# Router bookkeeping of a mixer and mixture-of-experts kernel in two batches, with a new tap, projection and transpose order in the mixer and a first normalisation on three engines

## The diff under test

Seven things change together. The routing of the first 12 tiles (three chunks) is done on VectorE between the take-outs of the last mixing, and its lists are written by GpSimd then; only the last four tiles are routed after the mixing. In the chunks after the first, the projection tiles of the long convolution come before those of the short one, and VectorE finishes the long convolution before the short one, with other numbers of taps before and during the mixing. The channel mean and variance stand earlier in TensorE's order, and those of the last chunk before the routing transposes of the chunk before it. The input transposes go through six, three or two banks, and the first projection tile of chunks 0 and 1 waits for one 128-column slab at a time. The square-root steps of the convolution's normalisation keep a temporary in PSUM. The first chunk's normalisation goes through PSUM, with the scale on VectorE and the shift on GpSimd for two tiles and on VectorE for two. The waits for the stores of the last rows move from VectorE, ahead of the routing, to GpSimd, ahead of the expert phase.

```diff
-TAPS_FIRST = (4, 14)
-TAPS_EARLY = (0, 0, 0, 14)
-TAPS_MIX = (None, (1, 2, 4, 6, 8, 10, 11, 13), (1, 2, 4, 6, 8, 10, 11, 13), (16, 18, 20, 22, 25, 27, 29, 31))
-TAPS_LN = 6
-MEAN_AT = (None, 9, 7, 5)
-VAR_AT = (None, 11, 10, 7)
-X_FILL = (0, 4, 8, 16)
-R_FILL = (12, 20, 24, 28)
+TAPS_FIRST = (4, 16)
+TAPS_EARLY = (0, 3, 10, 20)
+TAPS_MIX = (None, (4, 5, 7, 8, 10, 11, 12, 13), (10, 11, 12, 14, 15, 16, 17, 18), (21, 23, 25, 27, 29, 31, 31, 31))
+SPLIT = (NC - 1) * TPC
+ROUTED = (slice(0, SPLIT), slice(SPLIT, NT))
+MEAN_AT = (None, 7, 6, 4)
+VAR_AT = (None, 10, 8, 6)
+NORM_AT = (None, 9, 6)
...
-Z_NEXT = Z_POOL + Z_A + Z_B + Z_GATE
-Z_LAST = Z_POOL + Z_GATE + Z_B + Z_A
-Z_ORDER = (Z_FIRST, Z_NEXT, Z_NEXT, Z_LAST)
-FIRST_KIND = ("b", "a", "a", "b")
+Z_NEXT = Z_POOL + Z_B + Z_GATE + Z_A
...
 def z_tile(c, m):
-    return Z_ORDER[c][m]
+    return (Z_FIRST if c == 0 else Z_NEXT)[m]
...
-        return j % 2
+        return X_BANKS[c][j % len(X_BANKS[c])]
...
+    PREFIX, TOTAL = (6, 5), (7, 3)
...
             def x_transposes(c, js):
                 pe.wait_ge(S["h_ready"], (c + 1) * TPC)
-                wait(pe, "z_evac", c * NZ)
-                if c == 1:
-                    pe.wait_ge(S["yc_done"], TP)
+                if c >= 2:
+                    pe.wait_ge(S["z_evac"], c * NZ)
                 for j in js:
-                    ready, free = (("tA_ready", "tA_free"), ("tB_ready", "tB_free"))[j % 2]
-                    wait(pe, free, X_FILL[c] + j // 2)
+                    held = j - len(X_BANKS[c])
+                    if held >= 0:
+                        pe.wait_ge(S["x_low"], c * KD + held + 1)
+                    elif x_bank(c, j) == pool_bank(0, 0) and c == 1:
+                        pe.wait_ge(S["yc_done"], TP)
                     for i in range(TPC):
                         last = T.transpose(psum[x_bank(c, j)][:, i * P:(i + 1) * P], xin[:, i, j * P:(j + 1) * P], ident)
-                    last.then_inc(S[ready], 1)
+                    last.then_inc(S["x_turned"], 1)
...
                 hi, lo, bank = wsp[s][:, 0], wsp[s][:, 1], psum[g % 2][:]
                 for k in range(KD):
+                    if m == 0 and c < 2:
+                        pe.wait_ge(S["x_low"], c * KD + k + 1)
...
+            channel_mean(NC - 1)
             for i in range(TPC):
                 route_transposes(NC - 2, i)
                 route_logits(NC - 2, i)
-                if i == 1:
-                    channel_mean(NC - 1)
-            channel_variance(NC - 1)
-            for i in range(3):
-                mix(NC - 1, i)
+                if i == 0:
+                    channel_variance(NC - 1)
+            def prefix(b):
+                pe.wait_ge(S["assigned"], b + 1)
+                flat = asg[:, ROUTED[b], :].rearrange("p t e -> p (t e)")
+                n = flat.shape[1]
+                T.matmul(psum[PREFIX[b]][:, 0:n], con_s[:, TRI0:TRI0 + P], flat, start=True, stop=True).then_inc(S["prefix_ready"], 1)
+                T.matmul(psum[TOTAL[b]][:, 0:n], onesr[:], flat, start=True, stop=True).then_inc(S["prefix_ready"], 1)
+            mix(NC - 1, 0)
+            mix(NC - 1, 1)
+            mix_half(NC - 1, 2, 0)
+            prefix(0)
+            mix_half(NC - 1, 2, 1)
...
+            prefix(1)
...
+            def norm_first(i):
+                act.wait_ge(S["ln_stat"], 1)
+                for half in range(2):
+                    A.activation(psum[2 * i + half][:], xin[:, i, half * 512:(half + 1) * 512], ACT.Identity,
+                                 bias=nmr[:, 0, i:i + 1], scale=rstd[:, 0, i:i + 1]).then_inc(S["norm0"], 1)
...
-            norm_mix(NC - 2, 3)
             for i in range(TPC):
                 route_copy(NC - 2, i)
                 store_h2(NC - 2, i)
+                if i == 0:
+                    squares(NC - 1)
                 logits_copy(NC - 2, i)
+                if i == 0:
+                    norm_mix(NC - 2, 3)
                 if i == 2:
-                    squares(NC - 1)
-            conv_b_sigmoid(NC - 1)
+                    conv_b_sigmoid(NC - 1)
+            def probabilities(b):
+                act.wait_ge(S["exp_in"], b + 1)
+                A.activation(pr[:, ROUTED[b], :], lr[:, ROUTED[b], :], ACT.Exp).then_inc(S["exp_out"], 1)
+            probabilities(0)
...
+            def affine_first():
+                for i in range(TPC):
+                    for half in range(2):
+                        cols, bank = slice(half * 512, (half + 1) * 512), psum[2 * i + half][:]
+                        dve.wait_ge(S["norm0"], 2 * i + half + 1)
+                        V.tensor_tensor(xin[:, i, cols] if i < 2 else bank, bank, rowp[:, 0, cols], ALU.mult).then_inc(S["scaled0"], 1)
+                    if i >= 2:
+                        for half in range(2):
+                            cols, bank = slice(half * 512, (half + 1) * 512), psum[2 * i + half][:]
+                            dve.wait_ge(S["scaled0"], 2 * i + half + 1)
+                            last = V.tensor_tensor(xin[:, i, cols], bank, rowp[:, 1, cols], ALU.add)
+                            if half == 1:
+                                last.then_inc(S["h_ready"], 1)
...
-                wait(dve, "logits_ready", min(c, 2) * TPC)
-                rsqrt(ch, rs[:, 0, 0:CHUNK], rs[:, 1, 0:CHUNK], rt, psum[VAR][:])
+                rsqrt(ch, rs[:, 0, 0:CHUNK], rs[:, 1, 0:CHUNK], psum[VAR][:], psum[VAR][:])
...
+                conv_b(c - 1, range(done, KB))
+                if c + 1 < NC:
+                    ln_in_stats(c + 1)
+                centre(c - 1)
                 conv_a(c - 1)
                 if c + 1 < NC:
-                    conv_b(c - 1, range(done, done + TAPS_LN))
-                    ln_in_stats(c + 1)
-                    conv_b(c - 1, range(done + TAPS_LN, KB))
                     gain_in(c + 1)
-                else:
-                    conv_b(c - 1, range(done, KB))
-                centre(c - 1)
                 conv_b_norm(c - 1)
                 taps, done = TAPS_MIX[c], TAPS_EARLY[c]
...
+            ch = Chain(dve, "route_steps")
+            over = lambda a, n, m: a.unsqueeze(1).to_broadcast([P, n, m])
+            wide = lambda a, n: a.unsqueeze(2).to_broadcast([P, a.shape[1], n])
+            ie, ig, i4 = con_s[:, IE0:IE0 + E], con_s[:, IG0:IG0 + G], con_s[:, IG0:IG0 + EG]
+            gate_to = entry_s[:].bitcast(F32)
+            def route_logits(b):
+                tt = ROUTED[b]
+                n = tt.stop - tt.start
+                dve.wait_ge(S["logits_evac"], tt.stop)
+                ch.step(V.tensor_tensor(lr[:, tt], lg[:, tt], over(rb[:], n, E), ALU.add))
+                ch.step(V.tensor_reduce(rsm[:, tt], lr[:, tt], AXX, ALU.max))
+                V.tensor_tensor(lr[:, tt], lr[:, tt], wide(rsm[:, tt], E), ALU.subtract).then_inc(S["exp_in"], 1)
...
+            def route_group(b):
+                tt = ROUTED[b]
+                n = tt.stop - tt.start
+                dve.wait_ge(S["exp_out"], b + 1)
+                ch.step(V.tensor_reduce(rsm[:, tt], pr[:, tt], AXX, ALU.add))
...
+                ch.step(V.tensor_reduce(ing[:, tt], bigm[:, tt].rearrange("p t (k g) -> p t k g", g=G), AXX, ALU.add))
+            def route_experts(b):
+                tt = ROUTED[b]
+                n = tt.stop - tt.start
...
+                V.tensor_tensor(asg[:, tt], oh[:, 0, tt], oh[:, 1, tt], ALU.add).then_inc(S["assigned"], 1)
...
+            def route_slots(b):
+                tt = ROUTED[b]
+                n = tt.stop - tt.start
+                dve.wait_ge(S["prefix_ready"], 2 * b + 2)
+                for t in range(tt.start, tt.stop):
+                    at = (t - tt.start) * E
+                    ch.step(V.tensor_tensor(base[:, t + 1, :], base[:, t, :], psum[TOTAL[b]][:, at:at + E], ALU.add))
+                ch.step(V.tensor_tensor(slot[:, tt], base[:, tt, :], psum[PREFIX[b]][:, 0:n * E].rearrange("p (t e) -> p t e", e=E), ALU.add))
+                for k in range(2):
+                    ch.step(V.tensor_tensor(bigm[:, tt], oh[:, k, tt], slot[:, tt], ALU.mult))
...
+                    V.tensor_copy(slot_i[:, k, tt], slot_f[:, k, tt]).then_inc(S["slots_ready"], 1)
+            ch.step(V.memset(onesr[:], 1.0))
+            ch.step(V.memset(base[:, 0, :], 0.0))
+            route_logits(0)
+            mix_take(NC - 1, 0, 0)
+            route_group(0)
+            mix_take(NC - 1, 0, 1)
+            mix_stats(NC - 1, 0)
+            route_experts(0)
+            for i in range(1, 3):
                 mix_take(NC - 1, i, 0)
+                if i == 2:
+                    route_slots(0)
                 mix_take(NC - 1, i, 1)
                 mix_stats(NC - 1, i)
...
+            mix_take(NC - 1, 3, 0)
+            mix_take(NC - 1, 3, 1)
+            mix_stats(NC - 1, 3)
+            route_logits(1)
+            route_group(1)
+            route_experts(1)
+            route_slots(1)
...
+            dve.wait_ge(S["blocks_ready"], 1)
```

(136 more changed lines are left out.)

89 lines of the change are left out of this document (21 added, 68 removed).

## The program it belongs to

```python
def hybrid_mixer(h, ...):
    z = h @ w_in
    b_gate_c, a_val, ... = jnp.split(z, cuts, axis=-1)
    y_a = a_gate_b * causal_depthwise_conv(a_gate_c * a_val, conv_a_w)          # width 3
    v = b_val * jax.nn.sigmoid(b_gate)
    v = causal_depthwise_conv(v, conv_b_w) + conv_b_b                           # width 31
    y_b = jax.nn.silu(layer_norm(v, ln_conv_g, ln_conv_b))
    y_c = multiscale_pool(p_in, pool_w, pool_scale)
    return jnp.concatenate([y_a, y_b, y_c], axis=-1) @ w_out

def reference(x, ...):
    h = layer_norm(x, ln_in_g, ln_in_b)
    mix = hybrid_mixer(h, ...)
    h = layer_norm(DEEPNORM_ALPHA * h + mix, ln_mix_g, ln_mix_b)
    flat = h.reshape(b * s, d)
    expert_idx, gates = shared_router(flat, router_w, router_b)   # best group of four, two experts in it
    f = grouped_moe(flat, expert_idx, gates, w_gate, w_up, w_down)
    return layer_norm(DEEPNORM_ALPHA * flat + f, ln_ffn_g, ln_ffn_b)
```

## The kernel as it stood

| what | us |
|---|---|
| median of three runs (lowest, highest) | 1837.67 (1837.21, 1839.57) |
| profiled execution, its own time | 1835.45 |
| its span | 1833.4 |
| TensorE busy | 1556.5 (85%) |
| VectorE busy | 1230.1 (67%) |
| ScalarE busy | 761.9 (42%) |
| GpSimd busy | 671.5 (37%) |
| TensorE busy, granted clock, 520 to 600 | 67.92 of 80, 0.91 |
| the same, 600 to 680 | 72.30 of 80, 0.95 |
| the same, 680 to 720 | 23.30 of 40, 0.63 |
| the same, 800 to 840 | 3.78 of 40, 0.54 |
| the same, 840 to 880 | 0.00 of 40, 0.50 |
| VectorE busy, 300 to 400; 400 to 480; 480 to 520; 520 to 600 | 78.55; 62.95; 39.38; 52.56 |

### One profiled run, no edit

How to read it: one execution, slowest core, us unless ns; L and a number is a source line. 1 busy time by engine, 2 the same in 40 slices (tenths; PEclk the granted TensorE clock), 3 DMA queues, 4 the chain that set the end, 5 groups by cost and what they waited for, 6 DMA issues and landing times.

```text
span 1833.4 us, 22531 instructions
## 1 busy us (share of the span) xinstructions
PE 1556.5 (85%) x6596; PEld 1174.7 (64%) x6597; DVE 1230.1 (67%) x1772; ACT 761.9 (42%) x827; POOL 671.5 (37%) x441
## 2 busy tenths in 40 slices
PE   2998999899979986940499999999999999999930
PEld 1886765775658543430387878787787878787720
DVE  4598678957876965354165956568743656597858
ACT  2322212211212011130266866577654566688823
POOL 4470322122301130317454735354232545473615
PEclk9999999999989987955699999999999999999975
DMA  5978641843155412013378987779944777899974
GB/s 221 366 264 328 203 171 69 266 151 134 53 178 209 157 63 75 23 69 139 83 255 270 368 295 241 247 264 368 378 139 129 256 249 276 269 369 367 380 236 191
DMA packets 132521, 401.87 MB, mean 219 GB/s; under 512 B 9584, under 2 KB 11120, under 8 KB 123632
## 3 DMA queue, kind: packets, MB, share of 16 engines
q1 hardware_dynamic: 110544, 324.20, 47.7%
q0 software_dynamic: 14992, 51.45, 11.4%
q10 hardware_dynamic: 6944, 25.69, 3.5%
HBM read 323.13 MB, written 78.71 MB: 219 GB/s over the span
## 4 chain that ended last, share of the span: by engine, by line
PE 61%; DVE 21%; DMA 7%; issue 6%; POOL 3%; ACT 2%; ACTq 0%; DVEq 0%; POOLq 0%; SPq 0%
PE bank L559 8%; PE bank L658 7%; PE bank L656 7%; DVE bank L990 7%; PE bank L657 7%; PE bank L522 5%; PE bank L524 5%; PE bank L523 5%; PE bank L693 4%; PE bank L694 4%; PE bank L698 3%; DMA piece<-in_w_down 3%; DVE w_lo L1224 2%; POOL token_lists L1388 2%; DMA piece<-in_w_gate 2%
## 5 line engine op out<-in xcount | busy, mean ns | idle before, releaser
L1224 DVE TENSOR_TENSOR w_lo<-piece,w_hi 128x2048 fp32r<-128x2048 f32 x192 | 426.1, 2284 | 1.4 <-ACT w_hi L876 1.0
L876 ACT ACTIVATE w_hi<-piece 128x2048 fp32r<-128x2048 f32 x192 | 361.5, 1911 | 25.7 <-DMA piece<-in_w_down 16.0
L656 PE MATMUL bank<-w_hi,xT_hi 128*128 128x512 f32 x736 | 287.4, 391 | 1.8 <-DVE xT_lo L1228 1.8
L658 PE MATMUL bank<-w_hi,xT_lo 128*128 128x512 f32 x736 | 287.6, 391 | 0.0
L657 PE MATMUL bank<-w_lo,xT_hi 128*128 128x512 f32 x736 | 287.3, 390 | 0.0
L559 PE MATMUL bank<-wout,yT 128*128 128x512 f32 x512 | 225.2, 599 | 13.4 <-issue 13.3
L990 DVE SCALAR_TENSOR_TENSOR bank<-vbuf,par,bank 128x512 f32<-128x512 f32 x348 | 231.7, 748 | 0.1
L522 PE MATMUL bank<-hT_hi,wsp 128*128 128x512 f32 x544 | 217.4, 400 | 3.0 <-DVE hT_lo L973 3.0
L524 PE MATMUL bank<-hT_hi,wsp 128*128 128x512 f32 x544 | 212.8, 391 | 0.0
L523 PE MATMUL bank<-hT_lo,wsp 128*128 128x512 f32 x544 | 212.4, 390 | 0.0
L559 PEld LDWEIGHTS bank<-wout,yT 128*128 128x128 f32 x512 | 97.5, 192 | 132.8 <-issue 131.4
(11 more groups left out here) (182 smaller groups left out, 2324.5 us busy)
## 6 DMA issues: line engine op xcount, KB each, us to landing
piece<-in_w_gate SPq DMA_DIRECT2D x64, 1024.0 KB, 8.8
piece<-in_w_up SPq DMA_DIRECT2D x64, 1024.0 KB, 11.2
piece<-in_w_down SPq DMA_DIRECT2D x64, 1024.0 KB, 13.0
wsp<-w_in_split SPq DMA_DIRECT2D x51, 1024.0 KB, 4.9
w_in_split<-wsp SPq DMA_DIRECT2D x17, 1024.0 KB, 5.5
res<-in_w_in SPq DMA_DIRECT2D x17, 512.0 KB, 8.2
xin<-in_x SPq DMA_DIRECT2D x16, 512.0 KB, 6.2
h_scratch<-xin ACTq DMA_DIRECT2D x16, 512.0 KB, 6.8
```

Source lines behind the costliest of these rows:

```text
L656: T.matmul(bank, lhs_hi, rhs_hi, start=start, stop=False)
L658: return T.matmul(bank, lhs_lo, rhs_hi, start=False, stop=stop)
L876: A.activation(w_hi[p][:], piece[p][:], ACT.Copy).then_inc(S["w_hi_done"], 1)
L1224: V.tensor_tensor(w_lo[p][:], piece[p][:], w_hi[p][:].bitcast(F32), ALU.subtract).then_inc(S["w_lo_done"], 1)
```

## Forecast, written ahead of the run

The change acts on the first 892 us, where three stretches leave TensorE empty; the expert phase after it keeps TensorE full. Savings 43 + 14 + 18 + 8 = 83 give 1755 us, 1735 to 1778 in 8 of 10 cases.

## Measured

Change in run time: -4.9%.

The changed kernel takes 1747.92 us (median of four runs, 1746.99 to 1749.46), against 1837.44 for the kernel before (median of four, 1836.44 to 1839.57): the ratio is 0.9512, with a 95% interval of 0.9496 to 0.9529, so 89.5 us are gone. The profiled execution took 1749.46 us, its span is 1747.6; the two profiled executions differ by 86.0 us, a little less than the medians.

What follows compares the result with a forecast made beforehand.

Steps and rivals of the forecast that it cites:

- The way to a slower kernel: VectorE's queue late in every chunk, last mixing's take-outs and shifts stalled, costing more than the 83 saved: 1845; slower 0.02.
- The tail: Behind the last mixing, 93.4 us to the first gathered transpose: 34 and 13 go, 4 back, sum 43.
- The two large terms: Behind the last mixing: list writing of 45.7 us loses 34, routing steps of 31.6 us lose 13.
- The first batch in the last mixing: Fits VectorE's idle time there, but delays a take-out and the last shifts a little: 4 us back.
- The wait ahead of the last mixing: TensorE waits 13.3 us for the normalised convolution; mean, squares and variance ahead of routing transposes take 14 off.
- Chunks 1 to 3: VectorE sets the pace for long stretches; moved taps and short convolution return about 18 of some 30 us idle.
- the mixing that the forecast called paced by the taps: The mixing between 600 and 680 us, claimed to be paced by taps; no separate size given.
- The head: At the start, transposes run until 43.9 us; shared shifts save 6 and more banks 2, sum 8.
- The expert phase: After the first 892 us: keeps TensorE full and keeps its length.

## Looking back

### Why the prediction was right, and where its parts were not

The forecast was 1755 us, 83 less; 1747.9 was measured, 89.5 less. The main cause of the gain is that TensorE had stood idle in four places and the change fills or shortens them: its busy time is almost the same, 1556.5 us before and 1546.4 after, of spans of 1833.4 and 1747.6. Undone one at a time, the parts cost 34.1 us (all 16 tiles routed in one batch behind the last mixing: 1782.0), 26.8 (VectorE's old order with the short convolution first: 1774.7), 16.7 (mean and variance of the last chunk late: 1764.7) and 6.6 (the old normalisation and transposes at the head: 1754.6), together 84.2 of the 89.5, as differences of medians; against the kernel before, timed beside each run, the last is nearer to 4. Not undone by themselves were the projection order, the tap counts, the temporary in PSUM and the moved waits for stores.

That the sum came so near is in part luck. Its four terms were 43, 14, 18 and 8; the traces give 33.9, 19.8, 22.3 and 11.7. One was 9 too high, the other three together 14 too low. The way to a slower kernel that the prediction feared, VectorE late in every chunk and the take-outs of the last mixing stalled, came true in one place only: TensorE waits for nothing in chunks 2 and 3, and the last mixing is 9.1 us longer.

**The tail, forecast 47 saved and 4 given back, 43.** The steps behind the last mixing lost 43.0 us and the mixing itself grew by 9.1, so it was 34. The two large terms were near: list writing shrank from 45.7 to 12.0 us (34 forecast, 33.7 measured), the routing steps from 31.6 to 14.9 (13 forecast, 16.7 measured; a step on 512 columns that took 0.70 us takes 0.29 on 128). Two costs were mis-sized. The way from the last entry to the first gathered transpose was taken as unchanged; it grew from 16.2 to 23.7 us. The lists now end while expert weights load and the DMA engines are full (383 to 400 GB/s). With the first batch's entries held back so that they ended later, the engines moved 100 GB/s there and the way took 16.6 again. And the delay in the last mixing was put too low, as the next point shows.

**The first batch in the last mixing, forecast as a few microseconds.** The first three chunks' routing stands between VectorE's take-outs of the last mixing and was to cost 4 us with its delays; the mixing grew by 9.1. There is room: VectorE is busy 42.0 of 70.9 us. But what counts is when a take-out comes. Two steps of the expert choice on 12 to 48 columns, 0.2 us otherwise, took 2.3 us each. VectorE, then GpSimd, in the timeline of the changed kernel (start us, us, engine, line, operation):

```profile
688.70 0.21 DVE L1212 TENSOR_TENSOR toh<-con_s,tix 128x48 f32<-128x48 f32 x1
688.94 2.27 DVE L1213 SCALAR_TENSOR_TENSOR ing<-toh,ing 128x48 f32<-128x48 f32 x1
691.25 2.35 DVE L1214 SCALAR_TENSOR_TENSOR tix<-gmx,tix 128x12 f32<-128x12 f32 x1
693.63 0.56 DVE L1215 TENSOR_TENSOR oh<-con_s,tix 128x384 f32<-128x384 f32 x1
...
697.65 0.69 DVE L1106 SCALAR_TENSOR_TENSOR res<-res,bank 128x512 f32<-128x512 f32 x1
```

```profile
688.80 2.35 POOL L1392 TENSOR_TENSOR res<-res,rowp 128x1024 f32<-128x1024 f32 x1 [41.92 <-ACT res L784]
691.23 2.34 POOL L1394 TENSOR_TENSOR res<-res,rowp 128x1024 f32<-128x1024 f32 x1
```

Each slow step ends when GpSimd's multiplication or addition beside it ends. The Trainium skill, "SBUF — State Buffer", section "Who interferes with whom", says that VectorE and GpSimd share a pair of ports under an exclusive lock, that a VectorE instruction with two SBUF inputs contends for it with a GpSimd instruction that reads SBUF, and that the order of issue decides which is blocked. The trace agrees: the first slow step started 0.14 us after GpSimd's multiplication and took 2.3 us instead of 0.2. The take-out behind them came at 697.65, TensorE waited 3.8 us, and the next half of the mixing ran 9.61 us instead of 6.87, the granted clock at 0.50 (1.2 GHz) from 698 to 702. With that take-out moved between the two rounds of the choice the wait was 0.4 and the mixing 65.2 us instead of 70.9. These are 3.8 and 2.7 of the 9.1 us. The rest is mostly 1.3 us of prefix sums between two halves, and a last tile that took 15.5 us instead of 13.8, at a granted clock of 0.89 instead of 1.00. The last tile took 15.5 us with the take-out moved as well, so its low clock has another cause, which stays open.

**The wait ahead of the last mixing, forecast 14.** It was 19.8. The forecast put it down to mean, squares and variance that stood behind the routing transposes, and this was right: with them put back there, on TensorE and ScalarE, the wait of 13.4 us was back and the last mixing started 15.7 us later. It was undersized because the sum counted little beyond the wait of 13.3 itself; the stretch around it shrank too, and about four microseconds of that the order alone does not explain.

**Chunks 1 to 3, forecast 18 of some 30.** It was 22.3. The forecast was that VectorE sets the pace there, and that taps moved into chunk 2 and a short convolution put behind the long one return the idle time. Of this the new order held and the taps did not. Both waits for the long convolution's last tap are gone, and chunks 2 and 3 are 9.0 and 14.7 us shorter. But the mixing that the forecast called paced by the taps was not: it took 55.4 us before and 55.1 after, though the chain of waits ran over VectorE's taps there; TensorE was busy 55.32 of those 55.40. And the moved taps did none of it without VectorE's new order. With the short convolution and the input statistics put ahead of the last taps again, and all tap counts and the projection order kept new, the waits came back as 18.6 us, chunks 2 and 3 took 241.3 us together (241.8 before, 218.1 in the changed kernel), and the kernel took 1774.7 us.

**The head, forecast 8.** The forecast was 6 us for sharing the shifts and 2 for more transpose banks. It was 11.7 to the first projection: with the work shared, the last tile's shift ends at 26.6 instead of 32.8 us, as forecast, and the transposes take 5.75 us from there and not 11, so this term was 5 us and not 2. Chunk 1 then started 11.7 earlier and no more, because four microseconds saved in its transposes went into a wait of 4.1 us for its weights. With the old head the kernel took 1754.6 us, 6.6 more, less than the 11.5 us by which its first projection started later; 2.4 of these came back in the last mixing, which took 68.4 us and not 70.9.

**The expert phase, forecast as unchanged:** 941.1 and 942.9 us. So what was gained ahead of it was kept.

### What to carry to other kernels

When bookkeeping at a phase boundary is serial and its items come in groups, do it for the finished groups while the last one computes, and price what stays by its number of steps. Small steps slid in between the take-outs of a product that has two accumulation banks are not free: place each take-out at the earliest point at which TensorE can need it, and look which GpSimd operation runs beside. A chain of waits that runs over VectorE says who ended last, not that TensorE idled; TensorE's busy time in the same window tells what there is to win. To win it, put first what TensorE waits for, here the long convolution.

### What the runs showed of the hardware

An indirect list entry on GpSimd takes 0.97 us alone and 1.90 us while VectorE splits weights from SBUF into SBUF (2.28 us each, started every 2.2 us). In the changed kernel the splits run from 773.10 to 786.4. First an entry ahead of them, then two among them:

```profile
771.54 0.97 POOL L1440 DMA_INDIRECT token_lists<-entry_s,slot_i  x1 [0.30 <-issue]
...
776.53 1.90 POOL L1440 DMA_INDIRECT token_lists<-entry_s,slot_i  x1 [0.30 <-issue]
777.51 8.89 DVE L1281 TENSOR_TENSOR w_lo<-piece,w_hi 128x2048 fp32r<-128x2048 f32 x4
...
778.74 1.90 POOL L1440 DMA_INDIRECT token_lists<-entry_s,slot_i  x1 [0.30 <-issue]
```

The entries then come at the pace of the splits: one ends at 778.43 and the next at 780.64, each 0.9 us after the start of a new split (777.51 and 779.71), as if it had waited for the one before. With all tiles in one batch, and in the kernel before the change, the entries beside the splits took 1.90 us too. The Trainium skill, "SBUF — State Buffer", section "Who interferes with whom", infers that a VectorE operation of this kind takes only the read side of the shared ports, while the generation of DMA descriptors needs the write side. For these entries the measurement differs, and it decides. An entry also reads its slot numbers from SBUF, and no run separates that from its descriptors, nor isolates the port as the cause.

The granted clock after a short idle is not fixed by the length of the idle. After 3.8 us of waiting in the same place of the last mixing, the next half took 9.61 us in the changed kernel, at a granted clock of 0.74, and 9.65 to 9.85 in three more runs, but 7.13 us with the old head, at a granted clock of 1.00. What made the difference is open.
